# Cache compression: where the position bias is summed, and how often the value weights are loaded

### What is the reference?

```python
def compress_blocks(rows, cmp_pe, cmp_w1, cmp_w2):
    ...
    w1 = cmp_w1.reshape(2, CMP_BLOCK // CMP_STRIDE, CMP_STRIDE, HEAD_DIM, CMP_HIDDEN)
    lo = jnp.einsum('bnskgd,ksdh->bnkgh', sub, w1[:, 0])
    hi = jnp.einsum('bnskgd,ksdh->bnkgh', sub, w1[:, 1])
    pe_bias = jnp.einsum('kf,kfh->kh', cmp_pe.reshape(2, CMP_BLOCK * HEAD_DIM), cmp_w1)
    hid = jax.nn.gelu(lo[:, :-1] + hi[:, 1:] + pe_bias[:, None, :])
    return jnp.einsum('bnkgh,khd->bnkgd', hid, cmp_w2)
```

### Which lines change?

The sum moves from VectorE to GpSimd, where it is done in five instructions: `w1` is multiplied in place by the position values, and then halved four times by additions, 16 rows of 256 to 8, 4, 2 and 1. GpSimd does it for the keys between the two halves of the gather for unit 1, and for the values between the two halves of the gather for unit 2. Since the product overwrites `w1`, the value weights are loaded a second time after their sum, and their splitting waits for the second load.

```diff
-                def gather(u, b, first=False):
+                def gather(u, b, first=False, weighed=None):
...
                     for part in range(2):
                         if not first:
+                            if part == 1 and weighed is not None:
+                                weigh(weighed)
                             pool.wait_ge(turned, 16 * u - 8 + 8 * part)
                             pool.sem_inc(gather_go, 1)
...
+                chain = Link(pool, pe_chain)
+
+                def weigh(kv):
+
+                    if kv == 0:
+                        pool.wait_ge(pe_in, 16)
+                        pool.wait_ge(w_split, 4)
+                    else:
+                        pool.wait_ge(pb, 1)
+                    pool.wait_ge(w_in[kv], 16)
+                    chain(pool.tensor_tensor(w1[:, :, :], w1[:, :, :], bc(peT[:, kv, :].unsqueeze(2), [P, 16, CMP_H]), ALU.mult))
+                    for n in (8, 4, 2):
+                        chain(pool.tensor_tensor(w1[:, 0:n], w1[:, 0:n], w1[:, n:2 * n], ALU.add))
+                    chain(pool.tensor_tensor(pe_sum, w1[:, 0], w1[:, 1], ALU.add))
+                    pool.sem_inc(pe_summed, 1)
+                    pool.sem_inc(w_used, 1)
+
                 gather(0, 0, True)
-                with pool.Fori(1, DEC_B) as b:
+                gather(1, 1, weighed=0)
+                gather(2, 2, weighed=1)
+                with pool.Fori(3, DEC_B) as b:
                     gather(b, b)
...
-                sp.wait_ge(w_used, 1)
-                sp.dma_start(w1[:, :, :], w1_rows[:, 1]).then_inc(w_in[1], 16)
+                for n in range(2):
+                    sp.wait_ge(w_used, n + 1)
+                    sp.dma_start(w1[:, :, :], w1_rows[:, 1]).then_inc(w_in[1], 16)
...
-                        act.wait_ge(w_in[kv], 16)
+                        act.wait_ge(w_in[kv], 16 * kv + 16)
...
-                        v.wait_ge(w_in[kv], 16)
+                        v.wait_ge(w_in[kv], 16 * kv + 16)
...
-                chain = Link(v, pe_chain)
-
-                def weigh(kv, part):
-
-                    if part == 0:
-                        v.wait_ge(pe_in, 16)
-                        v.wait_ge(w_in[kv], 16)
-                        if kv == 1:
-                            v.wait_ge(pb, 1)
-                        else:
-                            v.wait_ge(w_split, 4)
-                    for t in range(8 * part, 8 * part + 8):
-                        if t == 0:
-                            chain(v.tensor_scalar(pe_sum, w1[:, t], peT[:, kv, t:t + 1], None, ALU.mult))
-                        else:
-                            chain(v.scalar_tensor_tensor(out=pe_sum, in0=w1[:, t], scalar=peT[:, kv, t:t + 1],
-                                                         in1=pe_sum, op0=ALU.mult, op1=ALU.add))
-                    if part == 1:
-                        v.sem_inc(pe_summed, 1)
-                        if kv == 0:
-                            v.sem_inc(w_used, 1)
...
-                        if bias and sp_ in (4, 5):
-                            weigh(0 if first else 1, sp_ - 4)
```

### Where does the old version spend its time?

The page is one execution under the profiler, slowest core; times in us unless marked ns, Lnnn a source line. Parts: engine busy times, 40 slices in busy tenths (PEclk is TensorE's granted clock), DMA queues, the critical chain, the costliest instruction groups (busy, mean ns, idle before and its releaser), DMA issues. The chain is left out here.

```text
span 2750.7 us, 32907 instructions
## 1 busy us (share of the span) xinstructions
PE 2280.1 (83%) x12060; PEld 1471.4 (53%) x12060; DVE 1259.4 (46%) x2348; ACT 1066.2 (39%) x2068; POOL 215.3 (8%) x278
## 2 busy tenths in 40 slices
PE   5899989999989789768772997698599997969881
PEld 3677777888768564433221466544256664533220
DVE  4766666666558932321114001477555553331114
ACT  5687777777741331200002001155345553201002
POOL 1011110111000000000001000000212120010001
PEclk9999999999989789869996997689899998969996
DMA  7744444444433450189994702000287773459994
GB/s 240 260 192 187 191 187 188 191 191 187 143 112 48 77 213 15 65 364 424 425 426 141 279 17 79 1 1 1 100 290 256 262 257 127 170 212 426 425 425 158
DMA packets 109682, 546.90 MB, mean 199 GB/s; under 512 B 35472, under 2 KB 43664, under 8 KB 74576
## 3 DMA queue, kind: packets, MB, share of 16 engines
q1 hardware_dynamic: 73568, 294.34, 28.6%
q0 software_dynamic: 25664, 227.55, 21.5%
q10 hardware_dynamic: 10320, 23.26, 2.3%
HBM read 502.21 MB, written 46.97 MB: 200 GB/s over the span
## 5 line engine op out<-in xcount | busy, mean ns | idle before, releaser
L1789 ACT COPY cc_rows<-cc_bank 64x512 f32<-64x512 f32 x512 | 297.6, 581 | 166.8 <-PE cc_bank L1694 132.9
L1757 PE MATMUL cc_bank<-cc_hi,cc_w_hi 128*128 128x512 f32 x768 | 331.0, 431 | 3.6 <-ACT cc_hid L1807 3.5
L1247 PE MATMUL moe_bank<-arena 128*64 128x512 f32 x1024 | 256.3, 658 | 61.2 <-DMA arena<-in_moe_w_gate_up 58.2
L1757 PE MATMUL cc_bank<-cc_hi,cc_w_lo 128*128 128x512 f32 x768 | 305.4, 398 | 0.0
L1247 PEld LDWEIGHTS moe_bank<-arena 128*64 128x64 f32 x1024 | 83.4, 151 | 231.1 <-issue 155.3
L1694 PE MATMUL cc_bank<-all_ident,cc_raw 128*128 128x128 f32 x1024 | 158.7, 279 | 47.4 <-DMA cc_raw<-in_cache_cmp_kv,cc_idx 27.2
L1694 PEld LDWEIGHTS cc_bank<-all_ident,cc_raw 128*128 128x128 f32 x1024 | 128.8, 143 | 87.6 <-issue 57.7
L1757 PEld LDWEIGHTS cc_bank<-cc_hi,cc_w_lo 128*128 128x128 f32 x768 | 146.2, 190 | 34.9
L1757 PEld LDWEIGHTS cc_bank<-cc_hi,cc_w_hi 128*128 128x128 f32 x768 | 146.9, 191 | 31.1 <-issue 10.6
L1299 DVE TENSOR_TENSOR arena<-arena,moe_bank 128x256 f32<-128x256 f32 x32 | 13.5, 421 | 305.7 <-ACT arena L1315 305.7
L1757 PE MATMUL cc_bank<-cc_lo_a,cc_w_hi 128*128 128x512 f32 x384 | 151.8, 395 | 0.0
(11 more groups left out here) (455 smaller groups left out, 3940.4 us busy)
## 6 DMA issues: line engine op xcount, KB each, us to landing
arena<-in_moe_w_gate_up SPq DMA_DIRECT2D x64, 2048.0 KB, 36.6
arena<-in_moe_w_down SPq DMA_DIRECT2D x64, 1024.0 KB, 39.5
y_rows<-arena ACTq DMA_DIRECT2D x32, 512.0 KB, 9.0
arena<-in_cache_win_kv SPq DMA_DIRECT2D x8, 1024.0 KB, 5.3
out_s_win<-in_cache_win_kv SPq DMA_DIRECT2D x8, 1008.0 KB
arena<-in_kv_w SPq DMA_DIRECT2D x3, 2048.0 KB, 12.9
y_rows<-cc_hid SPq DMA_DIRECT2D x1, 4352.0 KB, 48.5
arena<-in_b_w_qg SPq DMA_DIRECT2D x1, 4288.0 KB, 24.1
```

What stands on the lines that cost most here:

```text
L1247: ins = pe.matmul(BG[q][r, :], xgT[q][:, k, r], weights.gate_up[j % RING][e][:, k, :], start=(k == 0), stop=(k == KT - 1))
L1757: ins = pe.matmul(BM[n][:, :], w[:, var, sp_, P * m:P * m + P], (lo[r] if x is lo else x[:, r])[:, var, :, :], start=(sp_ == 0 and i == 0) ...
L1789: ins = nc.scalar.copy(dst, src)
```

### How fast was the old version?

| | |
|---|---|
| median of 3 runs | 2750.97 us (2750.44 to 2753.14) |
| span of the profiled execution | 2750.7 us |
| TensorE busy over the span | 83% |
| VectorE busy | 46% |
| GpSimd busy | 8% |
| the 32 instructions of the bias sum on VectorE | 30 of 485 ns and 2 of 346 ns (medians), 68.1 to 129.6 us |
| TensorE busy, 200 to 250 us | 48.99 us of 50 |
| TensorE busy, 50 to 75 and 75 to 100 us | 19.86 and 20.22 us of 25 |
| TensorE busy, 100 to 125 and 125 to 150 us | 23.30 and 22.54 us of 25 |
| VectorE busy, 200 to 250 us | 31.12 us of 50 |

### What did the forecast say?

TensorE was taken to set the time but to run short of work in the first two units. Delays of +7, +2 and +3 us summed to +12, taken as +10 since part hides: 2761 us, range 2751 to 2770.

### What happened to the run time?

The kernel needs nearly the same time, 0.45% more.

The kernel after the change takes 2763.87 us (2762.15 to 2768.78, 5 runs) against 2750.97 us before (2750.44 to 2756.94, 5 runs). The ratio is 1.0045, with a 95% interval of 1.0031 to 1.0058: slower by 12.9 us.

The account below looks back on a forecast made before the run.

Parts of the forecast that it names:

- Mutual blocking: GpSimd and two-input VectorE instructions shut each other out; GpSimd waits about 1 us at each of five links.
- GpSimd's price for two inputs: Each GpSimd sum: twice the one-input 0.94 ns per element, so 15 us for 7936 elements per partition.
- The keys' sum: On GpSimd in unit 0: ends near 81 us by itself, near 86 us with blocking.
- `position`: TensorE's in-order product in unit 0 waits for the keys' sum and comes 7 us late.
- VectorE's catching up: After the keys' sum, VectorE has about 2 us of work to catch up: +2 us.
- The values' sum costs 3 us: In unit 1 the values' sum on GpSimd blocks VectorE, about 3 us net.
- TensorE as 80% busy in both first units: TensorE runs short of work in the first two units: busy 80% there against 98% later.
- The late second half of the gather and the second load hide: Gather moves from 64.74 to about 86 us, not needed before about 99 us plus the delay; second weight load hides.
- The way to the other side: No blocking, sum at the floor: keys' sum ends at 73 us, kernel takes 2745 us; faster by over 0.2%: 5%.

Follow-up runs that it names:

- the shorter and the longer memsets: Kernel after the change, each GpSimd sum replaced by ten memsets: 2749.65 us; the same with one more memset of 4096 elements in each sum: 2753.28 us.

### Why was the prediction right, and which terms were off?

The prediction said 2761 us (+10) and the kernel takes 2763.87 us (+12.9). (A unit is the stage's work on one sequence; the keys' bias is summed in unit 0, that of the values in unit 1, and an output product is TensorE's product of a unit's activations with the second layer's weights.) The main cause of the outcome is that GpSimd's two-input instructions hold VectorE, and through VectorE ScalarE and TensorE. With memsets of the same length in all in their place, which read nothing, and every wait, gather and load kept, the kernel took 0.9994 (0.9985 to 1.0004) of the time before, against 1.0045 (1.0031 to 1.0058) with the real sum: 0.5%, or 14 us, hang on what GpSimd's sum does beyond taking time and writing. A VectorE subtraction of 0.68 us took 7.51 us beside GpSimd's product and 0.68 us beside the memsets. That it is the reading is argued: a memset differs from an addition in its operation too, and no run had GpSimd read without this.

- Mutual blocking, read from one tiny index copy of GpSimd of 1.07 us that ended together with a VectorE instruction: right. That copy started 0.20 us behind VectorE's instruction; in the kernel without any sum the same copy started at 37.83 us, 0.06 us ahead of VectorE's, and took 0.19 us. The Trainium skill ("SBUF — State Buffer", section "SBUF: two separate sides") tells of an exclusive lock for a whole instruction between GpSimd and a VectorE instruction with two SBUF inputs, and only if GpSimd's instruction reads SBUF. The traces agree: 7.51 us beside the product, which reads, and 0.68 us beside the memsets, which don't.
- GpSimd's price for two inputs, estimated at twice that for one (read from a bf16 instruction), 1.88 ns per element, or 15 us a sum with nothing in its way: right. The product took 7.03 us for 4096 elements when VectorE was idle at its start, 1.7 ns each (the other, 7.88 us, began behind a VectorE instruction), and the largest addition held VectorE for 4.30 us, 2.1 ns for each of 2048 elements. At these prices a sum of 4096 and 3840 elements takes 15 us, an estimate from these rows. A whole sum, with VectorE in between, took 18.9 and 18.1 us. The keys' sum was predicted to end at 81 us without blocking and at 86 us with it, and it ended at 84.3 us.
- `position`, TensorE's product that needs the sum, 7 us late because the sum is late: the size is near, 8.5 us (79.28 to 87.83 us), the wait stood somewhere else, so the near number is partly luck. TensorE didn't wait for the sum, which was done at 84.3 us, but 11.22 us for a bank that ScalarE couldn't empty while VectorE was held.
- VectorE's catching up adds 2 us in unit 0: this step missed. The delay shrank, from 8.5 us at `position` to 5.0 us at the first output product of unit 0 (101.17 to 106.17 us). From `position` to that product the kernel before takes 21.9 us and the kernel after 18.3 us, and 3.2 us go with the clock: before the change TensorE works at half clock (0.50 granted) from 80 to about 86 us, behind its idling, and after the change the low clock is over before `position`: of its 10 us 6 lie in the long wait, and the other 4 cost some 2 us that are part of the 8.5. VectorE's backlog isn't seen. Unit 0 was predicted at 9 us and measured at 5. Of these 5 us, 2.7 stand there without any holding: with GpSimd writing just as long and reading nothing, the same output product was 2.7 us late, behind a wait of 2.46 us for the late gather's rows.
- The values' sum costs 3 us: mis-sized. From the first output product of unit 0 to the end of the stage another 7.3 us were lost (12.3 - 5.0); with only the keys' sum on GpSimd the stage ended 5.9 us earlier than with both. Two waits of TensorE of 3.4 and 3.1 us are new in unit 1, and some 3 us go to the lowered clock behind them, which the prediction left out; two waits of 0.6 and 1.3 us that unit 1 had before are gone. The prediction took TensorE as 80% busy in both first units. That holds from 50 to 100 us; from 100 to 150 us, where the values' sum acts, the kernel before is 92% busy, so there was less slack to take up the holding. The two misses, +4 us in unit 0 and -4 us in unit 1, cancelled: that the total was close is luck in its split.
- The late second half of the gather and the second load hide: right for this kernel. With the sum on VectorE, the gather delayed in the same way and two loads, the time was 1.0002 (0.9993 to 1.0012) of before. It hides only because everything else is late as well: TensorE waited 0.16 us for the delayed rows in the kernel after the change, but 2.94 us with the gather delayed and the sum left on VectorE, and 3.15 and 2.46 us with the shorter and the longer memsets. With the sum on VectorE and the gather delayed, three of ten runs were also some 5 us longer than the rest, and the profile of one shows a wait of 3.27 us for the late rows of unit 2.
- The way to the other side, 2745 us without blocking and with a sum at the floor: oversized. With no sum at all the kernel took 0.9985 (0.9973 to 0.9998) of the time before, 3 to 4 us less and not 6: in unit 0 ScalarE then waited 7.7 us for the store of the spare rows, which reads the buffer it has to overwrite. About 0.15% (0.02 to 0.27%) was to be won by taking this work off VectorE for nothing.

### What carries over to other kernels?

Before moving elementwise work to GpSimd, ask what VectorE does meanwhile. If its instructions read two SBUF tensors and GpSimd's read SBUF too, expect what these traces show: the two engines take turns by whole instructions, and one long GpSimd instruction (7.9 us here) stops the chain behind VectorE; TensorE stood still 3.6 us after VectorE did. Write-only instructions of 0.3 to 3.5 us each, 18.3 us in a row, left VectorE's times as they were. Such holding is booked as busy time of VectorE (12.6 us more busy time here, although 15.2 us of instructions had been taken off): look for an instruction whose time is many times its usual one, not for idle time. And before taking a wait away, look up what would end last behind it: here, with the sum left out, it was a store that landed at 90 us and held the first unit where the sum had held it. Where the moved work stands between two halves of a gather, ask when the rows are needed too: landing 18 to 20 us after the gather was issued, they held TensorE for 2.5 to 3.2 us in three kernels in which GpSimd did not hold VectorE.

### What did the runs show of the hardware?

GpSimd's memsets of 7936 elements, done twice, took 14.7 us (0.93 ns per element with the links), and VectorE kept its 0.68 us beside them. VectorE's copy from a TensorE bank kept its 0.41 us while GpSimd was adding, and ScalarE's copies kept their 0.58 us throughout. During both sums the two engines alternate: after GpSimd's product one VectorE instruction comes through, then an addition, then the next, and what VectorE's instructions take over their usual times (4.30, 2.15, 1.06 and 0.53 us) halves with the additions. Who starts first goes first: GpSimd's index copy took 1.07 us when it started 0.20 us behind a VectorE instruction with two inputs, and 0.19 us when it started 0.06 us ahead of one. Unexpected was how little idling goes with a fall of TensorE's clock: around idle times of 3.37, 3.10 and, in the kernel with the gather delayed, 3.27 us windows of 1 us show the granted clock at its lower level (0.50) for 3.4, 3.4 and 6.8 us. In the idling of 11.22 us it fell 5 us after TensorE had stopped and stayed low for 10 us, 4 of them while TensorE worked again.
